# Gather rings of ten u rows and seven v rows, with the v gathers issued half a round later

### What does this kernel compute?

```python
def peer_ffn(xn, w_pq, sub_keys, u_tab, v_tab):
    q = jnp.einsum('td,de->te', xt, w_pq).reshape(T, PEER_HEADS, 2, PEER_DHALF)
    s = jnp.einsum('thcd,hcnd->thcn', q, sub_keys)
    s_top, i_top = lax.top_k(s, PEER_TOPK)
    ...
    ids = jnp.take_along_axis(...)                      # 8 heads x 16 experts a token
    gates = jax.nn.softmax(best, axis=-1)
    def expert_chunk(args):                             # 128 tokens
        xc, idc, gc = args
        u = jnp.take(u_tab, idc, axis=0)
        a = jax.nn.gelu(jnp.einsum('cd,chkd->chk', xc, u), approximate=False)
        vv = jnp.take(v_tab, idc, axis=0)
        return jnp.einsum('chk,chkd->cd', gc * a, vv)

def reference(x, ...):
    h = x + gla_mixer(rmsnorm(x), ...)
    h = h + peer_ffn(rmsnorm(h), ...)                   # layer 0
    k, v, c = shared_kv(h, ...)
    h = h + fox_mixer(rmsnorm(h), ..., k, v, c)
    h = h + peer_ffn(rmsnorm(h), ...)                   # layer 1
    return rmsnorm(h)
```

### Which lines change?

The rings become one tensor `both` of 17 rows, ten for u and seven for v. Row numbers run on through all phases, and a row's place is its number modulo the ring's length. GpSimd issues the v rows of a half after the u rows of the following half. The loops (`Fori`) over halves are written out. The first gathers wait, row by row, for the weight blocks that lay in their places. Room for the 17th row comes from a scratch tensor that is gone (`square`; its users write into `rows` or `xn`) and from smaller ones of the forget gate (`forget`, `cumT`). The product for the second tile's queries (`q1`) moves from after half 5 to around half 7, in two parts, and its copy on ScalarE to after half 8. The number of warm-up matmuls goes from 12 to 20.

```diff
-WARM = 12
+WARM = 20
+U_ROWS, V_ROWS = 10, 7
-        u_ring = sb("u_ring", [P, RING, D])
-        v_ring = sb("v_ring", [P, RING, D])
-        square = sb("square", [P, D], BF16)
+        both = sb("both", [P, U_ROWS + V_ROWS, D])
+        u_ring, v_ring = both[:, 0:U_ROWS, :], both[:, U_ROWS:, :]
...
         def in_halves(eng, half, ph, first, last):
-            at, turns = first, ph * ROUNDS
-            if at % 2 and at < last:
-                half(ph, turns + at // 2, 1)
-                at += 1
-            if last - at >= 4:
-                with eng.Fori(turns + at // 2, turns + last // 2) as r:
-                    half(ph, r, 0)
-                    half(ph, r, 1)
-                at = last // 2 * 2
-            for i in range(at, last):
-                half(ph, turns + i // 2, i % 2)
+            for i in range(first, last):
+                half(ph, ph * ROUNDS + i // 2, i % 2)
+
+        def u_row(n):
+            return u_loaded[n % U_ROWS], 16 * (n // U_ROWS + 1)
+
+        def v_row(n):
+            return v_loaded[n % V_ROWS], 16 * (n // V_ROWS + 1)
+
+        def summed(n):
+            r, j = divmod(n, RING)
+            if j in VEC_SLOTS:
+                return vec_free, VEC + r * VEC + VEC_SLOTS.index(j) + 1
+            return v_free, len(PE_SLOTS) + r * len(PE_SLOTS) + PE_SLOTS.index(j) + 1
...
+            def clear_of_weights(place):
+                key = blocks_under(place)
+                if key:
+                    pool.wait_ge(*multiplied(key))
+                    pool.sem_inc(issued, 1)
+
             def u_group(ph, g):
...
-                for j in range(first, first + SUB):
-                    at = r * RING + j - ph * SLOTS
-                    pool.wait_ge(u_free, r * RING + (j + 1))
+                for n in range(g * SUB, (g + 1) * SUB):
+                    at = n - ph * SLOTS
+                    if n < U_ROWS:
+                        clear_of_weights(n)
+                    else:
+                        pool.wait_ge(u_free, RING + n - U_ROWS + 1)
                     pool.indirect_dma_start(
-                        u_ring[:, j, :], None, u_rows, ...
+                        u_ring[:, n % U_ROWS, :], None, u_rows, ...
...
             def v_group(ph, g):
...
-                    if j in VEC_SLOTS:
-                        pool.wait_ge(vec_free, r * VEC + (VEC_SLOTS.index(j) + 1))
+                    if n < V_ROWS:
+                        clear_of_weights(U_ROWS + n)
                     else:
-                        pool.wait_ge(v_free, r * len(PE_SLOTS) + (PE_SLOTS.index(j) + 1))
+                        pool.wait_ge(*summed(n - V_ROWS))
...
-                    if g < 2:
-                        pool.wait_ge(*multiplied((("v", 1), ("v", 3))[g]))
-                        pool.sem_inc(issued, 1)
                     u_group(ph, g)
-                    if g < 2:
-                        pool.wait_ge(*multiplied((("r", 1), ("r", 3))[g]))
-                        pool.sem_inc(issued, 1)
-                    v_group(ph, g)
+                    if g:
+                        v_group((g - 1) // HALVES, g - 1)
+            v_group(len(PHASES) - 1, len(PHASES) * HALVES - 1)
...
-            queries_gla(1, "q1")
             experts(0, 5, 6)
...
-            experts(0, 7, 9)
+            queries_gla(1, "q1", [0])
+            experts(0, 7, 8)
+            queries_gla(1, "q1", [1])
+            experts(0, 8, 9)
```

More of the change, by code:

```diff
@@ L184, in pair_uses @@
     out.append((("r", 1), 2))
-    turn(("route", 0, 0, 1), ("k", 1), ("route", 0, 0, 2), ("q", 1), among=(0, 1))
-    turn("kdec", "state", *[("level", 1, i) for i in range(LEVELS)], among=(0, 1))
+    turn(("route", 0, 0, 1), ("k", 1), ("route", 0, 0, 2), among=(0, 1))
+    turn("kdec", "state", ("q", 1), *[("level", 1, i) for i in range(LEVELS)], among=(0, 1))
     turn(("o", 1), ("route", 0, 0, 3), ("T", "o0", 1), ("wo", 0, 1), ("T", "ffn0", 1), ("route", 0, 1, 0), ("route", 0, 1, 1),
@@ L282, in yoco_kernel @@
         b_f = sb("b_f", [FH, 1])
-        forget = sb("forget", [FH, 4, P])
-        cumT = sb("cumT", [FH, TILES * P])
+        forget = sb("forget", [FH, 3, P])
         neg_cumT = sb("neg_cumT", [FH, TILES * P])
@@ L320, in yoco_kernel @@
         places = [wbuf[:, i, :] for i in range(NW)] + [
-            ring[:, 2 * i:2 * i + 2, :].rearrange("p s d -> p (s d)")
-            for ring in (u_ring, v_ring) for i in range(RING_BLOCKS // 2)]
+            both[:, 2 * i:2 * i + 2, :].rearrange("p s d -> p (s d)") for i in range(RING_BLOCKS)]
         xT_kept = xn[:, 1, :].rearrange("p (c t) -> p c t", c=KC)
@@ L371, in yoco_kernel @@
         issued = sem("issued")
-        u_loaded = [sem(f"u_loaded{j}") for j in range(RING)]
-        v_loaded = [sem(f"v_loaded{j}") for j in range(RING)]
+        u_loaded = [sem(f"u_loaded{j}") for j in range(U_ROWS)]
+        v_loaded = [sem(f"v_loaded{j}") for j in range(V_ROWS)]
         u_free, v_free, vec_free = sem("u_free"), sem("v_free"), sem("vec_free")
@@ L422, in is_last, with blocks_under @@
         def is_last(r, j):
-            return type(r) is int and r == len(PHASES) * ROUNDS - 1 and j >= LAST_VEC
+            return r == len(PHASES) * ROUNDS - 1 and j >= LAST_VEC
         def in_halves(eng, half, ph, first, last):
-            at, turns = first, ph * ROUNDS
-            if at % 2 and at < last:
-                half(ph, turns + at // 2, 1)
-                at += 1
-            if last - at >= 4:
-                with eng.Fori(turns + at // 2, turns + last // 2) as r:
-                    half(ph, r, 0)
-                    half(ph, r, 1)
-                at = last // 2 * 2
-            for i in range(at, last):
-                half(ph, turns + i // 2, i % 2)
+            for i in range(first, last):
[9 more added lines that the diff above has]
+            return v_free, len(PE_SLOTS) + r * len(PE_SLOTS) + PE_SLOTS.index(j) + 1
+        def blocks_under(first):
+            i = first // 2
+            return (("v", i) if i < RING_BLOCKS // 2 else ("r", i - RING_BLOCKS // 2)) if i < RING_BLOCKS else None
         block = ctx.enter_context(nc.Block())
@@ L530, in _ @@
             v_rows = a["peer_v"].rearrange("l n d -> (l n) d")
+            def clear_of_weights(place):
[3 more added lines that the diff above has]
+                    pool.sem_inc(issued, 1)
             def u_group(ph, g):
                 b = PHASES[ph][1]
-                r, first = divmod(g * SUB, RING)
-                for j in range(first, first + SUB):
-                    at = r * RING + j - ph * SLOTS
-                    pool.wait_ge(u_free, r * RING + (j + 1))
+                for n in range(g * SUB, (g + 1) * SUB):
[4 more added lines that the diff above has]
+                        pool.wait_ge(u_free, RING + n - U_ROWS + 1)
@@ L539, in u_group @@
                     pool.indirect_dma_start(
-                        u_ring[:, j, :], None, u_rows, bass.IndirectOffsetOnAxis(ap=ids[:, b, at:at + 1], axis=0)
-                    ).then_inc(u_loaded[j], 16)
+                        u_ring[:, n % U_ROWS, :], None, u_rows,
+                        bass.IndirectOffsetOnAxis(ap=ids[:, b, at:at + 1], axis=0)
+                    ).then_inc(u_loaded[n % U_ROWS], 16)
             def v_group(ph, g):
                 b = PHASES[ph][1]
-                r, first = divmod(g * SUB, RING)
@@ L553, in v_group @@
                     pool.indirect_dma_start(
-                        v_ring[:, j, :], None, v_rows, bass.IndirectOffsetOnAxis(ap=ids[:, b, at:at + 1], axis=0)
-                    ).then_inc(v_loaded[j], 16)
+                        v_ring[:, n % V_ROWS, :], None, v_rows,
+                        bass.IndirectOffsetOnAxis(ap=ids[:, b, at:at + 1], axis=0)
+                    ).then_inc(v_loaded[n % V_ROWS], 16)
             for ph in range(len(PHASES)):
@@ L637, in level_apply @@
                 dve.wait_ge(fade_ready, fades(b, i))
+                if i == 0:
+                    dve.wait_ge(*freed(("q", b)))
                 if i >= 2:
@@ L791, in forget_gate @@
                 dve.wait_ge(f_log_ready, b + 1)
-                chained(nc.vector.tensor_tensor(forget[:, 3, :], forget[:, 1, :], forget[:, 2, :], ALU.subtract))
+                chained(nc.vector.tensor_tensor(forget[:, 2, :], forget[:, 0, :], forget[:, 1, :], ALU.subtract))
                 t = slice(b * P, (b + 1) * P)
-                chained(nc.vector.tensor_tensor_scan(cumT[:, t], ones[0:FH, :], forget[:, 3, :],
-                                                     cumT[:, b * P - 1:b * P] if b else 0.0, ALU.mult, ALU.add))
-                nc.vector.tensor_scalar(neg_cumT[:, t], cumT[:, t], -1.0, None, ALU.mult).then_inc(cum_ready, 1)
+                nc.vector.tensor_tensor_scan(neg_cumT[:, t], ones[0:FH, :], forget[:, 2, :],
+                                             neg_cumT[:, b * P - 1:b * P] if b else 0.0, ALU.mult, ALU.add
+                                             ).then_inc(cum_ready, 1)
             def att_max(b, c):
```

(41 more changed lines are left out.)

### What does the profiler show before the change?

One profiled execution on the slowest core, in us unless ns is written; L12 is line 12 of the kernel. 1 busy time (PEld: TensorE's weight loads), 2 busy tenths in 40 slices (PEclk: granted clock), 3 DMA queues, 4 the chain that ended last, 5 costly groups with the idle time before them and its releaser, 6 DMA issues.

```text
span 1651.5 us, 15625 instructions
## 1 busy us (share of the span) xinstructions
PE 1266.9 (77%) x4534; PEld 711.2 (43%) x4560; DVE 1114.4 (67%) x2405; ACT 514.7 (31%) x1398; POOL 1013.5 (61%) x1061
## 2 busy tenths in 40 slices
PE   8988786677855897786896599888878677766664
PEld 6554543343532555543362264644445244322221
DVE  3328777757678756756569848765647879955556
ACT  3222235422223312354213331255322222322222
POOL 3007757775657563665667756566567776777774
PEclk8999998888977898987998799998899788778877
DMA  9248999999999899998999999999899999999997
GB/s 379 58 164 305 417 418 406 413 402 382 415 418 420 317 362 385 414 420 335 382 416 418 416 352 418 419 419 369 295 418 418 413 387 371 388 418 420 420 420 296
DMA packets 186333, 623.57 MB, mean 378 GB/s; under 512 B 25600, under 2 KB 25600, under 8 KB 186256
## 3 DMA queue, kind: packets, MB, share of 16 engines
q0 software_dynamic: 147456, 536.94, 81.6%
q1 hardware_dynamic: 38800, 85.71, 13.7%
HBM read 621.53 MB, written 1.05 MB: 377 GB/s over the span
## 4 chain that ended last, share of the span: by engine, by line
PE 44%; DVE 23%; DMA 16%; issue 7%; ACT 5%; POOL 4%; DVEq 0%; SPq 0%; ACTq 0%
PE acc L1648 23%; DMA u_ring<-in_peer_u,ids 11%; DVE u_ring L838 11%; DVE h L848 6%; PE pair L1501 6%; PE pair L1573 5%; PE pair L1488 5%; POOL v_ring L553 3%; DMA wbuf<-in_peer_w_q 2%; ACT L1219 2%; DMA wbuf<-in_fox_w_o 1%; ACT weights_s L1224 1%; POOL u_ring L539 1%; ACT diag L1232 1%; DVE scratch L702 1%
## 5 line engine op out<-in xcount | busy, mean ns | idle before, releaser
L1648 PE MATMUL acc<-v_ring,diag 128*128 128x512 f32 x1524 | 785.4, 673 | 310.6 <-ACT diag L1232 307.2
L838 DVE SCALAR_TENSOR_TENSOR u_ring<-u_ring,pair 128x1024 f32<-128x1024 f32 x508 | 601.4, 1217 | 221.5 <-DMA u_ring<-in_peer_u,ids 216.8
L553 POOL DMA_INDIRECT v_ring<-in_peer_v,ids x512 | 501.9, 980 | 346.5 <-PE acc L1648 236.9
L539 POOL DMA_INDIRECT u_ring<-in_peer_u,ids x512 | 498.8, 974 | 271.7 <-issue 235.4
L1648 PEld LDWEIGHTS acc<-v_ring,diag 128*128 128x128 f32 x1524 | 322.7, 218 | 720.3 <-issue 586.4
L1219 ACT ACTIVATE gelus<-dots 128x4 f32<-128x4 f32 x128 | 26.5, 207 | 583.6 <-DVE u_ring L838 583.2
L848 DVE SCALAR_TENSOR_TENSOR h<-v_ring,weights_s,h 128x1024 f32<-128x1024 f32 x128 | 164.3, 1283 | 17.9 <-ACT weights_s L1224 11.1
L1232 ACT ACTIVATE diag<-ident,weights_s 128x128 f32<-128x128 f32 x381 | 125.3, 391 | 7.0
L1219 ACT ACT_TABLE_LOAD x56 | 71.8, 1283 | 163.5 <-DVE u_ring L838 163.0
L1573 PE MATMUL pair<-xT,wbuf 128*128 128x128 f32 x896 | 109.4, 286 | 14.5 <-DMA wbuf<-in_peer_w_q 12.6
L1573 PEld LDWEIGHTS pair<-xT,wbuf 128*128 128x128 f32 x896 | 108.5, 202 | 18.0 <-DMA wbuf<-in_peer_w_q 13.9
(11 more groups left out here) (199 smaller groups left out, 1064.2 us busy)
## 6 DMA issues: line engine op xcount, KB each, us to landing
wbuf<-in_peer_w_q SPq DMA_DIRECT2D x24, 1024.0 KB, 12.0
wbuf<-in_kv_w SPq DMA_DIRECT2D x10, 1024.0 KB, 9.7
u_ring<-in_peer_u,ids POOLq DMA_INDIRECT x512, 8.4
v_ring<-in_peer_v,ids POOLq DMA_INDIRECT x512, 7.3
wbuf<-in_fox_w_q SPq DMA_DIRECT2D x8, 1024.0 KB, 10.0
wbuf<-in_fox_w_o SPq DMA_DIRECT2D x8, 1024.0 KB, 10.5
wbuf<-in_gla_w_o SPq DMA_DIRECT2D x7, 1024.0 KB, 9.4
wbuf<-in_gla_w_in SPq DMA_DIRECT2D x6, 1024.0 KB, 10.0
```

The source lines that it names most:

```text
L539: pool.indirect_dma_start(u_ring[:, j, :], None, u_rows, bass.IndirectOffsetOnAxis(ap=ids[:, b, at:at + 1], axis=0)).then_inc(u_loaded[j], 16)
L553: pool.indirect_dma_start(v_ring[:, j, :], None, v_rows, bass.IndirectOffsetOnAxis(ap=ids[:, b, at:at + 1], axis=0)).then_inc(v_loaded[j], 16)
L838: nc.vector.scalar_tensor_tensor(out=u_ring[:, j, :], in0=u_ring[:, j, :], scalar=1.0, in1=near, op0=ALU.mult, op1=ALU.mult, accum_out=dot ...
L1648: ins = nc.tensor.matmul(acc[:, i, :], diag[:, k, :], v_ring[:, j, i * HALF:(i + 1) * HALF], start=False, stop=False)
```

### What were the times without the change?

| | before |
|---|---|
| median time of three runs | 1648.81 us |
| the profiled execution's own time | 1653.26 us |
| its span in the profile | 1651.5 us |
| PE / VectorE / ScalarE / GpSimd busy | 77% / 67% / 31% / 61% |
| bytes moved by DMA | 623.57 MB, mean 378 GB/s |
| indirect gathers (software queue) | 147456 packets, 536.94 MB, 81.6% of 16 engines' span |
| weights and the rest (hardware queue) | 38800 packets, 85.71 MB, 13.7% |
| mean granted TensorE clock | 0.873 |

### What happened to the run time?

New time over old: 1.0043, so close to no change.

The changed kernel is slower: 1655.9 us (median of ten runs, 1651.37 to 1658.44) against 1648.3 us for the kernel before on the same chip, a ratio of 1.0043 with a 95% interval of 1.003 to 1.0057.

The account below looks back on a forecast made before the run. The prediction took the memory path to bound most of the kernel. Half of the 22 us of DMA idle time in the five dense stretches, 11 us, was to come back, giving 1638 us, range 1617 to 1658.

Parts of the forecast that it names:

- three rows more of effective room (four, less the one the ring loses): In the v ring: later issue gains four rows, the shorter ring loses one; with two more u rows, about 6 us.
- The four rows that the later issue was to give: GpSimd's v gathers: each v row asked for four u rows later, so it lies in the ring for less time.
- a ring shorter by one loses one row: In the v ring: its missing row takes one row from the four that later issue gives, leaving three.
- the five stretches dense with weight products: Where DMA share drops to 0.84 to 0.96; five idle shares make 22 us, the time that can be won.
- half of 22 us of idle time was to come back: In the five dense stretches: half of the 22 us DMA idle time was to be won, 11 us.
- two more u rows are worth something: In the u ring: two more rows, with three of v room, carry about 6 us over each PE-bound spell.
- The strongest way to the other side: VectorE's late v rows free u rows late; DMA runs dry some 2 us in ten rounds, near 1660 us; slower 0.20.
- 128 turns: VectorE adding v rows 2 and 3 of a round: waits there only 17.9 us in total before the change.
- memory sets the pace in the steady stretch: Steady stretch: DMA share 1.03 at 420 GB/s, the same bytes moved, so nothing to be won.
- the loops written out are worth almost nothing: In the programs: removing the loops gains almost nothing where memory is the limit.
- the tail keeps its chain: At the kernel's end: the chain of work stays as before the change.
- The start: At the kernel's beginning: the chain of work stays as before the change.

### Why was the prediction wrong?

The prediction was 1638 us, faster; the change measured 1655.9 us against 1648.3, slower by 0.43%. The main cause is the v ring's eighth row. With the later issue kept and the rings put back to eight and eight, the kernel took 1641.6 us (0.9960 of the kernel before); with eight u rows and seven v rows it took 1655.5 us (1.0036); with nine and eight 1638.7 us (0.9929). So the missing eighth row costs 0.76 points at eight u rows and 0.83 points against the change itself, 12 to 14 us, more than the 0.40 points that the later issue and the rest of the change gain together.

The step that failed is "three rows more of effective room (four, less the one the ring loses)". The four rows that the later issue was to give were right in direction and too many. Taken from the issue of a v gather to the end of the matmuls that sum its row (slots 128 to 255, the rows that TensorE adds), the mean time with rings of eight fell from 23.6 us with the old order to 20.0 us with the later issue: 3.6 us, where four rows at 1.25 us are 5.0. The changed kernel's 17.7 us, against 23.8 us before, owes more to the shorter ring: with that and the old order it was 18.8 us already.

The second half, that a ring shorter by one loses one row, is where the step broke. GpSimd issues v rows in groups of four, the half rounds, and TensorE sums them by the same halves. In a ring of eight every row of a group needs the place of a row two halves back. In a ring of seven the fourth row needs the first row of the half just before, which TensorE sums a half later. The trace shows it: of 206.4 us of longer waits (over 0.4 us) at v rows, 204.8 us stand at fourth rows, where it had been 21.1 of 233.8 us before. The fourth row then holds up the u rows behind it, for all gathers are in one queue. So at every fourth row one place less costs half a round of running ahead, and the DMA shares in the five stretches dense with weight products stayed where they were (0.86, 0.97, 0.89, 0.93, 0.84) where half of 22 us of idle time was to come back. With rings of eight and eight the share over 500 to 900 us rose from 0.98 to 1.00 and the rate from 387 to 395 GB/s.

The gain itself was there to be had. The same seventeen rows shared out as nine and eight, with the later issue, took 0.9929 of the kernel before, and 1638 of 1648.8 us is 0.9934. At the times of the five dense stretches that kernel shows DMA shares of 0.92, 0.99, 0.91, 1.01 and 0.95, though it runs 3 to 10 us ahead of the changed kernel there and so does not do quite the same work. That the two ratios agree so closely is in part luck: 0.16 points of the gain come from the rest of the change, which the prediction put at almost nothing.

That two more u rows are worth something with the v ring so short was the next error: ten u rows took 1655.9 us (1.0043) and eight 1655.5 us (1.0036), level within their intervals. In the changed kernel GpSimd waits 215.9 us at v rows for sums and 48.8 us at u rows for dot products. Where the v ring has eight rows it is the other way: with rings of eight 53.4 us and 201.8 us, and with a ninth u row the ratio goes from 0.9960 to 0.9929, a further gain whose intervals just overlap.

The later issue itself was judged rightly in direction: with rings of eight it took 1641.6 us against 1645.3 with the old order, 3.7 us where 11 had been predicted for order and rows together. With ten u rows and seven v rows it is worth far more, 1655.9 against 1688.0 us; GpSimd's idle time before all gathers is then 617.7 us instead of 651.1 us, and VectorE waits 27.8 us for u rows to land instead of 335.3 us. It could not make up for the ring.

The strongest way to the other side that was named, VectorE standing at its own v rows and freeing u rows late, came true as a wait and not as a cause. VectorE's idle time there, before 128 adds in 64 rounds (the prediction's "128 turns" are the adds), rose from 17.9 to 171.1 us, while its idle time at u rows fell from 221.5 to 31.9 us; at its v rows it is 144.2 us with rings of eight too, and that kernel is faster than the one before. The end near 1660 us was foretold for the wrong reason. What was not named is that TensorE now also waits for v rows to land, 77.3 us in the changed kernel and 51.3 us with rings of eight, where the waits of the kernel before show none.

That memory sets the pace in the steady stretch fits, with 420 GB/s before and after, but is not shown: GpSimd issues a gather every 1.25 us there and never waits longer than 0.4 us, so its own pace would give the same rate. That the loops written out are worth almost nothing was nearly right; with them, the moved product, the buffers and the warm-up alone the kernel took 1645.3 us, 0.9984. That the tail keeps its chain held as far as it was tried: with the last two halves issued in the old order the kernel took 1656.3 us, no better. The start was not tried by itself.

Not tried was a ring of seven with other groups, which would show the rule of the fourth row without changing the number of rows. That the eighth row is the cause is shown by the times; that it acts through the fourth row of each half rests on the traces.

### What carries over to other kernels?

Where a ring is filled and emptied in groups, look at which group the last row of a filled group waits for: a ring shorter than two groups ties it to the group just before, and so costs that row a group of running ahead and not one row. Where two rings are fed from one in-order queue, look at the queue's idle time by ring, and give a row to the ring at which it stands. More room in the other one was worth nothing here (1655.9 us with ten u rows, 1655.5 us with eight). Before asking later for rows, ask who waits next, for the wait will move. Here, with rings of eight, GpSimd's waits moved from sums on TensorE (235.3 us with the old order, 53.4 us with the later issue) to dot products on VectorE (40.3 and 201.8 us).

### What did the runs show of the hardware?

GpSimd has next to no speed in hand for catching up. A gather of 128 rows of 4 KB mostly takes it 0.94 us and 0.30 us pass before the next, 1.24 us in all, and a row at 420 GB/s takes 1.25 us. After waits of 5.57 and 4.09 us in the changed kernel's trace it went on at the same 1.24 us. Thus, in these traces, time lost in that queue is not made up by faster issuing afterwards. Which of the two rates binds in the steady stretch can't be told apart here. The Trainium skill's page "DMA: Bandwidth & Descriptors", section "SWDGE vs HWDGE vs iDMA", says that only one queue is allocated for transfers issued from GpSimd; the page of the profile agrees, with all 147456 packets of the gathers on one software queue.
